# A hybrid decoder layer on eight cores: another order for the third phase of each step

## The chip, the cores and the metric

The kernel runs on one Trainium2 chip (trn2), on all of its eight cores. Each core takes two of the sixteen sequences, and no core waits for another. The metric is the time in device microseconds (us) of the slowest core. Inside a core five engines work side by side, each through its own list of instructions in order: TensorE (PE), ScalarE (ACT), VectorE (DVE), GpSimd (POOL) and SyncE (SP), which only issues DMAs here. They meet at semaphores.

## What is computed

One layer. The input is normalised and goes through one projection of 2,636 columns. Its result feeds two branches, an attention with chosen keys and a state-space mixer. Both are joined by the out-projection, normalised and added to the input, and a squared-ReLU MLP with its own two norms follows.

```
u = rms_norm(h, norm_pre_mix[i])
proj = u @ w_in[i]
q, k, v, qi, ki, wi, z, xbc, dt = jnp.split(proj, offsets, axis=-1)
ki = layer_norm(ki, k_idx_ln_w[i], k_idx_ln_b[i])
attn = sparse_attention(q, k, v, qi, ki, wi, rel_bias)   # top 256 keys by an indexer's score
ssd = ssd_mixer(z, xbc, dt, ...)                          # conv of 4 taps, SiLU, chunked scan, gated norm
mix = jnp.concatenate([attn, ssd], axis=-1) @ w_out[i]
h = h + rms_norm(mix, norm_post_mix[i])
f = rms_norm(h, norm_pre_mlp[i]) @ w_mlp_up[i]
f = jnp.square(jax.nn.relu(f)) @ w_mlp_down[i]
h = h + rms_norm(f, norm_post_mlp[i])
```

x is (16, 2048, 1024) in float32, with 8 attention heads and 8 mixer heads of 64, and 4,096 columns in the MLP.

## The kernel before

A core's 4,096 tokens are cut into 16 pairs of two tiles of 128 tokens; pair p is 0 to 15, and pairs 0 to 7 are the first sequence. Work is cut into stages, each a name, a pair and a number. The list `order` (L467 to L492) holds all stages, and every engine walks through that one list, doing its own part of each stage and skipping those in which it has none. So the list fixes the order on every engine at once, and a stage that an engine has to wait for holds everything behind it on that engine. `weave` mixes two lists evenly.

A step p of the loop has three phases for pairs 1 to 15:

- First phase: the indexer's scores (I) of pair p woven with the MLP's up-projection (U) of pair p-2 and the first half of the mixer's scan (X) of pair p-1. DVE adds up the scores (L1269).
- Then stage T puts 26 rounds of bisection for the 256th largest score on DVE (L1302 to L1311), closed by the mask (L1323). It runs beside the second and third phases. T is left out for the first pair of each sequence.
- Second phase: attention (AT) of pair p-1 and the down-projection (D) of pair p-2, the scan's second half, and the norm of the input (AN) and the step sizes (SN).
- F, the last norm of pair p-2: ACT reads the four result banks of D, twice over (L1165, L1173), POOL adds (L1485, L1487), and SP stores the output (L1639) and loads the residual for the next pair (L1586). SP waits there for POOL, and everything later in its list waits with it.
- Third phase, `s_third(p, p-1, p+1)`. Its stages:
  - S0 and S1, convolutions for the tokens (L705, banks 0 and 1 of PSUM half `al`); S2 the one for B (L717, bank 2); S3 and S4 (L729, banks 3 and 0). On ACT the results of S0 to S3 are all read in S3, with SiLU (L1035 to L1046), and that of S4 in S4. S5 makes the cumulative sums and the product of B and C (L736 to L743; ACT L1052 to L1062).
  - X19, the last turning of the scan's output (L803; it borrows bank 2 of `al`; ACT L1107, L1111).
  - A0 and A1, turnings of the normed input (L575, banks 0 and 1 of half `be`; ACT L922). A2 to A12, eleven blocks of the input projection: A2, A3 the queries (banks 2, 3; ACT L929), A4 keys and raw index keys (bank 0; ACT L935, L939), A5 index queries (bank 1), followed on PE by a centring product (L600) that needs what ACT wrote in L939, A6 to A9 the convolution's input (ACT L953), with the variance product (L610) in A7 and its logarithm and exponential (L958, L960) on ACT, A10 the values (bank 2; ACT L974 to L979), A11 and A12 the gate (banks 0 and 1; ACT L984).
  - O0 to O3, the out-projection (L818, all four banks of `be`). The norm of its result hangs on O3 on ACT (L1123 to L1132, one token tile after the other) and on POOL (L1470, L1473). O4, the next norm, is ACT's alone (L1138 to L1146). O20 and O21 turn its result (L828, banks 2 and 3; ACT L1152).

PE waits for `b_free[bank]` before it writes a bank of `be`, and for `a_free[bank]` in `al`: the semaphore of whoever read it last. After D, `b_free` of banks 0 and 1 is the first evacuation of F (L1173, tile 0), and that of banks 2 and 3 the second.

Weights come in blocks of 512 KB (`wblk`, L1606) through a ring of five buffers. SP loads them in the order in which stages take them, at most four ahead of the stage it stands at. The blocks of F's successors beyond the fourth are issued only when SP has got past F. In pairs 0 and 1 SP, DVE and POOL still convert the weights themselves (W, C).

A6 on ACT also waits for a small copy on POOL (L1373) that needs S0 to S4 of the pair before.

Of the kernel before, what the change touches and what calls it, by code (L numbers as in the profile page):

```python
# [128 lines left out]
def weave(a, b):  # L129

    out, i, j = [], 0, 0
    while i < len(a) or j < len(b):
        if j >= len(b) or (i < len(a) and i * len(b) <= j * len(a)):
            out.append(a[i])
            i += 1
        else:
            out.append(b[j])
            j += 1
    return out


def build(nseq=2, nt=16):
# [281 lines left out]
    def cut(stage, p, n):  # L424
        return [(stage, p, k) for k in range(n)] if 0 <= p < NP else []

    def first(p):
        return p == 0
# [19 lines left out]
    def at_before_idx(p):  # L448
        return p - 1 if first(p) else p - 2

    def s_mix(po, pa):
        o, a, t = cut("O", po, 5), cut("A", pa, 13), cut("O2", po, 2)
        return o[0:4] + a[2:9] + o[4:5] + a[9:12] + t[0:1] + a[12:13] + t[1:2]

    def s_third(ps, po, pa):

        return (cut("S", ps, 4) + s_X(po, 19, 20) + cut("A", pa, 2) + cut("S", ps, 6)[4:5]
                + weave(cut("S", ps, 6)[5:6], s_mix(po, pa)))

    def s_X(p, lo, hi):  # L460
        return cut("X", p, 20)[lo:hi]
# [6 lines left out]
    for p in range(NP + 2):  # L468
        at = len(order)
        pa = p + 1 if p + 1 < NP and not first(p + 1) else -1  # L470
        up, dn = cut("U", p - 2, 16), cut("D", p - 2, 16)
        if first(p) or p >= NP:
            order += weave(s_AT(p - 1), weave(up, s_X(p - 1, 0, 10)) + weave(dn[0:8], s_X(p - 1, 10, 19))
                           + cut("AN", p, 2) + dn[8:16])
            order += cut("F", p - 2, 1) + s_third(-1, p - 1, p if p < NP else -1)
            order += s_I(p) + cut("T", p, 1) + cut("AN", pa, 2) + cut("SN", p, 1) + s_third(p, -1, pa)
        else:
            order += weave(weave(s_I(p), up), s_X(p - 1, 0, 10)) + cut("T", p, 1)
            both = weave(s_AT(p - 1), dn)
            h = len(both) // 2  # L480
            order += weave(both[0:h], s_X(p - 1, 10, 19))
            order += weave(both[h:], cut("AN", pa, 2) + cut("SN", p, 1))
            order += cut("F", p - 2, 1) + s_third(p, p - 1, pa)

        if p == 0:
            order[at:] = start(order[at:])
        elif p == 1:
            n = order.index(("T", 1, 0))
            order[at:n] = weave(order[at:n], cut("W", 0, NW + 3)[14:])
            n = order.index(("T", 1, 0))  # L490
            m = order.index(("S", 1, 0))
            order[n + 1:m] = weave(order[n + 1:m], cut("C", 0, 18))  # L492
# [1207 lines left out]
```

## Time and profile before

| | us |
|---|---|
| median of 3 runs | 2896.64 |
| lowest and highest | 2891.55, 2935.21 |
| the profiled execution | 2886.81 |
| its span, first to last instruction of the slowest core | 2885.3 |
| spans of the eight cores | 2867.4 to 2885.3 |
| PE, PE's weight loads, DVE busy | 2220.3 (77%), 1362.1 (47%), 1903.9 (66%) |
| ACT, POOL busy | 1546.7 (54%), 1150.2 (40%) |

The profiled execution is one of its own, beside the three runs. A busy PE is not a PE at its peak, since matmuls are pipelined. The time that matters is the one between the last instruction that sets a stage free and the first that uses it, so the rows below are mostly of one third phase, that of step 3, which starts 576.0 us into the span.

### The profile page before, as it was taken

How to read it: one execution, taken by the hardware profiler on the slowest of the kernel's cores; microseconds unless marked ns; L12 is line 12 of the kernel's file. 1: busy time of each engine (PE TensorE's matmuls, PEld its weight loads, DVE VectorE, ACT ScalarE, POOL GpSimd, SP SyncE). 2: the span in 40 equal slices, each digit the busy share in tenths (PEclk: the TensorE clock that was granted, in tenths of full speed). 3: DMA queues.
4: the chain of work that ended last, by engine and by line, in shares of the span. 5: the costliest groups of instructions: out<-in, count | busy, mean ns of one | idle time of the engine just before them, and what ended most of it. 6: DMA issues, size and time to landing. Idle time of an engine off the chain costs nothing.

```text
span 2885.3 us, 46660 instructions; the slowest of 8 cores (2867.4 to 2885.3 us)
## 1 busy us (share of the span) xinstructions
PE 2220.3 (77%) x14629; PEld 1362.1 (47%) x14629; DVE 1903.9 (66%) x3147; ACT 1546.7 (54%) x2771; POOL 1150.2 (40%) x916
## 2 busy tenths in 40 slices
PE   1553788978788887878878798989788787882967
PEld 0331546464554635436346465556463634531525
DVE  1128275878889999998005466687989999998000
ACT  3234456565665656555555555566566555543541
POOL 1015344445372513615236363636262433612533
PEclk9875899999898998989989899999999999996989
DMA  9889965555454535436346656565463534421446
GB/s 287 277 272 190 204 217 191 197 187 183 164 169 161 183 117 176 139 127 204 108 140 197 212 176 212 176 212 176 169 196 133 195 120 161 146 95 66 139 153 212
DMA packets 159634, 507.61 MB, mean 176 GB/s; under 512 B 15521, under 2 KB 45217, under 8 KB 156322
## 3 DMA queue, kind: packets, MB, share of 16 engines
q1 hardware_dynamic: 148354, 489.42, 51.9%
q0 software_dynamic: 11040, 15.21, 3.4%
q8 instruction: 124, 2.03, 0.3%
q14 instruction: 116, 0.95, 0.1%
HBM read 480.45 MB, written 42.99 MB: 181 GB/s over the span
## 4 chain that ended last, share of the span: by engine, by line
DVE 34%; PE 32%; ACT 11%; issue 9%; DMA 6%; POOL 4%; SPq 2%; DVEq 1%; ACTq 0%; POOLq 0%
DVE arena L1302 21%; PE be L853 8%; DVE arena L1269 6%; PE be L840 6%; PE be L565 5%; PE be L818 3%; PE al L676 2%; DVE arena L1309 2%; DMA arena<-wblk 2%; DMA arena<-x 2%; DVE arena L1305 2%; PE al L692 2%; DVE arena L1311 1%; PE al L673 1%; SPq L1606 1%
## 5 line engine op out<-in xcount | busy, mean ns | idle before, releaser
L1302 DVE TENSOR_SCALAR_CACHE_REDUCE arena<-arena 128x384 int8<-128x384 f32 (+6 forms) x728 | 1045.6, 1473 | 0.8 <-issue 0.8
L1269 DVE SCALAR_TENSOR_TENSOR arena<-arena 128x512 f32<-128x512 f32 (+3 forms) x320 | 363.6, 1145 | 361.5 <-ACT arena L999 338.2
L840 PE MATMUL be<-arena 128*128 128x256 bf16 x4096 | 497.7, 280 | 14.1 <-ACT arena L1159 6.6
L853 PE MATMUL be<-arena 128*128 128x512 bf16 x2048 | 489.7, 387 | 5.5 <-DMA arena<-wblk 5.0
L1012 ACT ACTIVATE arena<-al 128x1024 bf16<-128x1024 f32 x272 | 278.0, 1022 | 375.8 <-PE al L676 243.4
L1479 POOL TENSOR_TENSOR arena<-arena 128x512 bf16<-128x512 f32 x256 | 309.9, 1217 | 386.8 <-ACT arena L1159 386.2
L840 PEld LDWEIGHTS be<-arena 128*128 128x128 bf16 x4096 | 400.4, 100 | 94.6 <-issue 37.6
L565 PE MATMUL be<-arena 128*128 128x256 bf16 x2048 | 272.7, 300 | 108.7 <-ACT arena L1132 89.7
L853 PEld LDWEIGHTS be<-arena 128*128 128x128 bf16 x2048 | 204.2, 100 | 253.2 <-issue 28.5
L565 PEld LDWEIGHTS be<-arena 128*128 128x128 bf16 x2048 | 218.8, 108 | 164.1 <-issue 117.2
L1159 ACT ACTIVATE arena<-be 128x512 f32<-128x512 f32 x256 | 152.6, 597 | 179.2 <-PE be L840 164.1
L673 PE MATMUL al<-arena 64*128 64x512 bf16 x544 | 109.5, 396 | 149.4 <-ACT arena L1012 116.7
L1462 POOL TENSOR_TENSOR arena<-arena 128x512 bf16<-128x512 f32 x32 | 40.6, 1269 | 407.9 <-ACT arena L1021 407.9
L1309 DVE TENSOR_TENSOR arena<-arena 128x2 f32<-128x2 f32 x364 | 144.4, 397 | 65.1 <-DVE arena L1305 65.1
L999 ACT ACTIVATE arena<-al 128x1024 f32<-128x1024 f32 (+3 forms) x160 | 143.5, 898 | 80.4 <-DVE arena L1269 79.8
L692 PE MATMUL al<-arena 128*128 128x512 bf16 x544 | 169.3, 394 | 3.3 <-ACT arena L1012 3.3
L676 PE MATMUL al<-arena 128*128 128x512 bf16 x544 | 171.2, 397 | 0.0
L673 PEld LDWEIGHTS al<-arena 64*128 64x128 bf16 x544 | 28.8, 93 | 255.4 <-issue 254.5
L1305 DVE SCALAR_TENSOR_TENSOR arena<-arena 128x2 f32<-128x2 f32 x364 | 118.6, 326 | 39.6 <-DVE arena L1302 1.8
L818 PE MATMUL be<-arena 128*128 128x512 bf16 x512 | 128.8, 415 | 6.0 <-ACT arena L1107 5.9
L1311 DVE TENSOR_TENSOR arena<-arena 128x2 f32<-128x2 f32 x364 | 106.3, 292 | 39.8 <-DVE arena L1309 2.4
L1470 POOL TENSOR_TENSOR arena<-arena 128x1024 f32<-128x1024 f32 x32 | 75.1, 2346 | 143.0 <-ACT arena L1132 143.0
(183 smaller groups left out, 3190.1 us busy)
## 6 DMA issues: line engine op xcount, KB each, us to landing
arena<-wblk SPq DMA_DIRECT2D x752, 512.0 KB, 4.6
arena<-x SPq DMA_DIRECT2D x64, 512.0 KB, 4.8
arena<-w_up SPq DMA_DIRECT2D x16, 1024.0 KB, 12.1
out<-arena SPq DMA_DIRECT2D x32, 512.0 KB, 3.0
arena<-w_in SPq DMA_DIRECT2D x8, 1408.0 KB, 14.5
wblk<-arena SPq DMA_DIRECT2D x16, 512.0 KB, 12.3
wblk<-w_down POOLq DMA_DIRECT2D x16, 512.0 KB, 50.0
wblk<-arena POOLq DMA_DIRECT2D x8, 704.0 KB, 14.2
```

The lines of the kernel that those rows point to most:

```text
L565: mm = e.matmul(out=bb(bank)[:, col:col + 256], lhsT=wv[:, kc, c0:c0 + 128], rhs=uT[:, kc, :], start=(kc == 0), stop=(kc == 7))
L676: mm = e.matmul(out=ab(g), lhsT=negm[:, a, j * 128:(j + 1) * 128], rhs=I4, start=False, stop=(i - j > 1))
L692: mm = e.matmul(out=ab(2 + g), lhsT=v1[:, tile_at(j - 1), 64 * g:64 * g + 128], rhs=E_sb[n % 2][:, g, :], start=(j == 1), stop=(j == i + 1))
L818: mm = e.matmul(out=bb(2 * a + nh), lhsT=mixT[:, 4 * cg + c4, a * 128:(a + 1) * 128], rhs=w[:, c4, :], start=(cg == 0 and c4 == 0), stop=( ...
L840: mm = e.matmul(out=bb(k % 2)[:, f * 256:(f + 1) * 256], lhsT=wv[:, kc, f * 128:(f + 1) * 128], rhs=hnT[:, kc, :], start=(kc == 0), stop=( ...
L853: mm = e.matmul(out=bb(2 * a + nh), lhsT=aT[:, 4 * fg + f4, a * 128:(a + 1) * 128], rhs=w[:, f4, :], start=(fg == 0 and f4 == 0), stop=(fg ...
L1012: e.activation(out=flat(E_sb[n % 2]), in_=ab(0, 2), func=AF.Exp, scale=0.125).then_inc(a_E, 1)
L1269: e.scalar_tensor_tensor(out=Sc, in0=rr[n % 2][:, half, 0:wd], scalar=wI[p % 2][:, a, h:h + 1], in1=pert[:, c:c + wd] if h == 0 else Sc, o ...
L1302: e.tensor_scalar(out=junk8[:, a, 0:n], in0=S2[:, a, 0:n], scalar1=thr[:, a:a + 1], scalar2=None, op0=ALU.is_ge, op1=ALU.add, accum_out=cn ...
L1305: e.scalar_tensor_tensor(out=uw, in0=cnt, scalar=float(topk) - 0.5, in1=wtab[:, :, k], op0=ALU.is_ge, op1=ALU.mult).then_inc(v_uw, 1)
L1309: e.tensor_tensor(out=thr, in0=uw, in1=thp, op=ALU.add).then_inc(v_th, 1)
L1479: e.tensor_tensor(out=aT[:, 2 * k:2 * k + 2, :].rearrange("p a b -> p (a b)"), in0=r32[k % 2], in1=r32[k % 2], op=ALU.mult).then_inc(o_aT, 1)
```

## The change

The body of `s_third` is replaced, and `s_mix` with it. Nothing is computed otherwise; only the order of the stages changes, on all engines.

```diff
-    def s_mix(po, pa):
-        o, a, t = cut("O", po, 5), cut("A", pa, 13), cut("O2", po, 2)
-        return o[0:4] + a[2:9] + o[4:5] + a[9:12] + t[0:1] + a[12:13] + t[1:2]
-
     def s_third(ps, po, pa):
 
-        return (cut("S", ps, 4) + s_X(po, 19, 20) + cut("A", pa, 2) + cut("S", ps, 6)[4:5]
-                + weave(cut("S", ps, 6)[5:6], s_mix(po, pa)))
+        s, o, a, x = cut("S", ps, 6), cut("O", po, 5), cut("A", pa, 13), s_X(po, 19, 20)
+        return (a[0:2] + s[0:2] + x + a[2:4] + o[0:4] + s[2:4] + a[4:7] + s[4:5] + a[7:9] + o[4:5] + a[9:11]
+                + s[5:6] + a[11:13] + cut("O2", po, 2))
```

Written out for a middle pair:

```
before  S0 S1 S2 S3 X19 A0 A1 S4 S5 O0 O1 O2 O3 A2 A3 A4 A5 A6 A7 A8 O4 A9 A10 A11 O20 A12 O21
after   A0 A1 S0 S1 X19 A2 A3 O0 O1 O2 O3 S2 S3 A4 A5 A6 S4 A7 A8 O4 A9 A10 S5 A11 A12 O20 O21
```

## Rows read from the trace of the kernel before

**Rows 1.** The page's chain of work that ended last, by engine.

```profile
DVE 34%; PE 32%; ACT 11%; issue 9%; DMA 6%; POOL 4%; SPq 2%; DVEq 1%; ACTq 0%; POOLq 0%
```

**Rows 2.** Timeline (start us, us, engine, line, count, [idle before, releaser]): DVE begins the next scores.

```profile
634.00 1.62 DVE L1269 SCALAR_TENSOR_TENSOR arena<-arena 128x512 f32<-128x512 f32 x2 [6.75 <-ACT arena L999]
...
790.80 1.62 DVE L1269 SCALAR_TENSOR_TENSOR arena<-arena 128x512 f32<-128x512 f32 x2 [1.52 <-ACT arena L999]
...
962.13 3.19 DVE L1269 SCALAR_TENSOR_TENSOR arena<-arena 128x512 f32<-128x512 f32 x2
...
1952.36 1.62 DVE L1269 SCALAR_TENSOR_TENSOR arena<-arena 128x512 f32<-128x512 f32 x2 [7.57 <-ACT arena L999]
...
2109.93 1.62 DVE L1269 SCALAR_TENSOR_TENSOR arena<-arena 128x512 f32<-128x512 f32 x2 [0.69 <-ACT arena L999]
```

**Rows 3.** Timeline of PE, end of step 5's third phase: the next scores' first product.

```profile
954.13 0.39 PE L651 MATMUL al<-arena 64*128 64x512 bf16 x2
```

**Rows 4.** Waits over the whole span (us, times, longest).

```profile
PE be L565 <- ACT arena L1132: 89.7, 14, 6.7
...
PE al L673 <- DVE arena L1323: 32.7, 1, 32.7
```

**Rows 5.** Timeline of PE through the third phase of step 3.

```profile
576.02 0.39 PE L705 MATMUL al<-arena 128*128 128x128 bf16 x4
...
579.90 0.40 PE L717 MATMUL al<-arena 128*128 128x128 bf16 x4
...
581.85 1.05 PE L729 MATMUL al<-arena 128*128 128x256 bf16 x8
585.78 0.59 PE L803 MATMUL al<-arena 128*128 128x128 bf16 x4 [2.87 <-ACT arena L1038]
...
591.12 0.38 PE L743 MATMUL al<-arena 128*128 128x128 bf16 x4 [1.37 <-ACT arena L1046]
591.46 7.07 PE L818 MATMUL be<-arena 128*128 128x512 bf16 x32
604.88 9.31 PE L565 MATMUL be<-arena 128*128 128x256 bf16 x64 [6.35 <-ACT arena L1132]
...
628.45 0.61 PE L828 MATMUL be<-arena 128*128 128x128 bf16 x8 [3.68 <-ACT arena L979]
...
634.15 3.66 PE L840 MATMUL be<-arena 128*128 128x256 bf16 x32
```

**Rows 6.** Windows (PE busy, clock granted to it, DMA share, GB/s): after the longest wait.

```profile
604.80:608.40 3.60, 3.52 (x17) 0.50 0.02 5
```

**Rows 7.** Timeline of ACT through the same phase.

```profile
580.62 2.12 ACT L1173 ACTIVATE arena<-be,arena 128x1024 f32<-128x1024 f32 x2
582.76 1.28 ACT L1035 ACT_TABLE_LOAD   x1
...
586.45 0.85 ACT L1046 ACTIVATE arena<-al,arena 128x256 bf16<-128x256 f32 x2
...
603.51 1.11 ACT L1132 ACTIVATE arena<-be,arena 128x1024 f32<-128x1024 f32 x1
...
612.82 0.38 ACT L939 ACTIVATE arena<-be 128x256 f32<-128x256 f32 x1
...
621.38 1.05 ACT L1138 ACTIVATE arena<-arena 128x1024 bf16<-128x1024 f32 x1
...
628.11 0.19 ACT L979 ACTIVATE arena<-be 128x16 f32<-128x16 f32 x1
...
632.77 1.04 ACT L999 ACTIVATE arena<-al 128x1024 f32<-128x1024 f32 x1
```

**Rows 8.** Timelines of POOL and of SP's queue: F ends, weight loads begin.

```profile
589.19 2.35 POOL L1487 TENSOR_TENSOR arena<-arena 128x1024 f32<-128x1024 f32 x1
...
592.51 56.19 SPq L1606 DMA_DIRECT2D arena<-wblk  x23
```

**Rows 9.** DMA issues at 592.51 alone: count, KB each, us to landing.

```profile
arena<-wblk SPq DMA_DIRECT2D x1, 512.0 KB, 5.8
```

**Rows 10.** Windows, as rows 6: step 1's stretch while weights are converted.

```profile
246.00:300.00 54.00, 25.54 (x143) 0.61 1.01 169
```

## The prediction

> **What bounds the kernel now.** I read the page's chain first: DVE holds 34% of it and PE 32% [rows 1], so the kernel has stretches of both kinds, and a shorter or longer third phase counts only in those where PE sets the pace. To tell them apart I looked on DVE's timeline at each place where the next scores begin, right after a third phase. Where DVE sat idle before it, until ACT's L999, the third phase came last; where it did not, the bisection did. In step 3 DVE idled 6.75 us, in step 4 1.52 us, in step 5 not at all, and there PE had been ready at 954.13, 8.0 us before DVE at 962.13 [rows 2, 3]. Steps 6 and 7 are as step 5. In the second sequence the idle times are 7.57 us at step 11 and 0.69 at step 12, and none after [rows 2]. Step 15 is followed by a wait of 32.7 us of PE for the mask [rows 4], which swallows anything. So the steps that count are 1, 2, 3, 4 and 8, 9, 10, 11, 12; steps 5, 6, 7, 13, 14, 15 are covered, by 8 us or more for a loss, fully for a gain.
>
> Then I went through one third phase on PE's timeline. From 576.02 to the up-projection at 634.15 it takes 58.1 us and has four waits: 2.87 us of X19 for SiLU's read of bank 2, 1.37 of S5, 6.35 of A2 for the norm of the out-projection (14 times in the run, 89.7 us) and 3.68 of O20 for the values' evacuation [rows 4, 5]. After the 6.35 us PE runs at a granted clock of 0.50, its lower level of 1.2 GHz: 16 matmuls in 3.52 us [rows 6], against 3.66 for 32 of the same shape at full clock [rows 5]. One weight block is thus 1.8 us on PE.
>
> **What the change does, step by step, in step 3.** The same matmuls, activations and DMAs are issued; what changes is which wait ends last.
>
> *A0 first.* A0 writes a bank that D filled, so it waits for F's first copy. F's copies run 580.62 to 582.74, so the first is out at 581.7 [rows 7]. Before, 5.8 us of S0 to S3 covered F; now PE stands from 576.0 to 581.7. A0 and A1 take 1.1 to 1.9 us (16 turnings; X19's four take 0.59 at most, eight of O20 0.61 [rows 5]). S0 and S1 take 3.9 (576.02 to 579.90), X19 0.6, A2 and A3 3.6, O0 and O1 3.5 (half of 7.07) [rows 5]: 581.7 + 1.9 + 3.9 + 0.6 + 3.6 + 3.5 = 595.2. X19's old wait is gone, since it no longer follows S2 in its bank.
>
> *The blocks behind F.* SP is at most four blocks ahead when it stops at F, and now these four are A2, A3, O0 and O1 instead of O0 to O3. POOL ends F at 591.5 and the first weight load leaves at 592.51 [rows 8]. It lands 5.8 us later, at 598.3 [rows 9], behind the residual's load. Before, that was A2's block, wanted at 604.9; now it is O2's, wanted at 595.2 or soon after. PE stands about 3 us, and whatever the clock cost after the first stall lies inside that wait. O2 and O3 then end at 598.3 + 3.5 = 601.8. Before, O3 ended at 598.5 (591.46 + 7.07). Call the end of O3 e: it is **3.3 us later**. Bounds: 0 to 5 us, from a load that lands as fast as PE wants it to one that trails the residual by another 1.7.
>
> *The norm and what ACT does behind it.* Before, ACT finished both copies of the norm at 604.6, which is e + 6.1 [rows 5, 7]. Now PE does S2 and S3 meanwhile (1.95 and 1.05 us [rows 5]) and A4 needs only tile 0's copy, at e + 3.2. A4 and A5 end at e + 6.8. That is the gain for which A2's wait of 6.35 goes. But on ACT S3's block now stands between the norm and A4: a table load of 1.28 and six activations, 582.76 to 587.30, 4.5 us [rows 7]. It starts at e + 6.1 and ends at e + 10.6. Only then come L935 and L939 (0.65 together by their 0.38 each, overlapped [rows 7]), e + 11.3. PE's centring product in A5 waits for L939, and PE being in order, A6, S4, A7 wait behind it: a **new wait of 4.5 us**. Together with the 3.2 us in which nothing is lost, the old 6.35 has shrunk to 4.5, and part of it is paid in clock as before.
>
> *From there to the end.* PE: L600 0.5, A6 1.8, S4 1.05, A7 1.8, L610 0.5 make 5.6, e + 16.9. A stand of 2.87 to 6.35 us was followed by low clock before [rows 6], so I add 1.5 (0 to 1.8, one block at half clock): e + 18.4. ACT then needs the other table for the logarithm, 1.28 (before, the table was still there), plus, by the 0.38 to 0.6 that reads of such tiles take, about 0.9 for L958 and L960 and 1.5 for A8's evacuation and the index keys: e + 22.1. From O4's start to the values' evacuation it is 621.38 to 628.30, 6.9 us [rows 7]: e + 29.0. O20 waits for that still; A11 and A12 do not cover it, because PE is done with them near e + 27. Old O20 stood 3.68, new about 2. Behind it ACT has S5's four small reads (1.3), the gate (1.1), two turned tiles (1.0 each, as L999's 1.04 for the same size [rows 7]) and then L999 (1.0): e + 34.4. Before, L999 ended at 633.81, e + 35.3. So after e the new order wins **0.9 us**, or 2.4 with no clock loss. For PE the up-projection follows the second turned tile and half of the scan's first product, e + 35.1 (before 634.15, e + 35.6).
>
> Sum for DVE's next scores: +3.3 - 0.9 = +2.4; for PE's up-projection +3.3 - 0.5 = +2.8. I take **+2.7 us a step**, with bounds of -2 (no late block, no clock loss) and +6 (the load later by 1.7, a whole block more at low clock).
>
> *A rule of the skill.* ACT's switch of tables took 1.28 us here [rows 7]. The Trainium skill (ScalarE: Activation LUTs, "What ACT_TABLE_LOAD costs") puts every switch to another set at about 2.66 us with the drain. Two switches that were covered now lie on the path, so by that figure each step would lose 2.8 us more than by the row; this is an estimate from that page, and the row is used.
>
> *Steps 0 and 1.* Here the DMA engines are saturated (share 1.01 [rows 10]) and the order of block loads counts more than PE. In step 1 there is no F, A2, A3, O0 and O1 are in the ring early, and the loads behind start as soon as A2 is done rather than after O0, some 9 us sooner by my estimate. Part returns when the converted weights are waited for. I take -4 (0 to -9). Step 0 has no out-projection: 0 (-3 to +5).
>
> **Sum.** Step 1: -4. Steps 2 and 3: 2 x 2.7. Step 4: 2.7, as DVE already waits for it. Steps 8 to 11: 4 x 2.7. Step 12: 2.7, as it too waited for ACT (0.69). Covered steps: 0. That is 8 x 2.7 - 4 = +17.6, so 2886.8 + 17.6 = 2904 against the profiled execution. The median of the runs is 9.8 above that execution; I add about half of this, 5, and predict **2909 us**.
>
> **Rivals.**
> 1. *The two new stalls are smaller than I work out.* O2's block is there in time (another order in the queue), and the clock doesn't fall in A5's stand. Then a step gives -2 + 0.9, about -1 to 0, and with step 1 the time is 2886 to 2897: no change. For it: the load row is of one issue. Against it: SP's stop at F is in the code. Chance 0.25.
> 2. *The gain is whole.* The phase's groups go through other banks while ACT reads the old ones. The Trainium skill (Perfetto Trace Analysis, "Matmuls") says that independent groups should rotate through banks so that evacuations overlap; this order does so more. If A2's 6.35, X19's 2.87, S5's 1.37, O20's 3.68 and 3.5 of low clock all went and only A0's 5.7 came, a step would win 12, but steps 3 and 11 at most 6.8 and 7.6, 4 and 12 1.5 and 0.7 [rows 2]: 4 x 12 + 16.6 + 4 = 69, so 2820 to 2830. Against it: ACT's list holds SiLU's 4.5 us ahead of A4 whatever the banks. Chance 0.06.
> 3. *The ends turn against it.* PE stands three times in 30 us, and if the clock stays at 0.50 from A0 to A7, the work from O2 to A7 (3.5 + 3 + 3.6 + 5.6 = 16 us, less what the waits hide) costs up to 9 more a step: 8 x (2.7 + 8) - 4 = 82, so 2970. It decides from 7.8 us a step on. Chance 0.05.
> 4. My forecast, a loss of 1 to 5 us a step: 0.64.
>
> **Chances and range.** About 2% (58 us) is what a measurement of this kernel can tell from no change. Faster by more: 0.05 (rival 2). Slower by more: 0.05 (rival 3). Within: 0.90. For 8 in 10 the range takes rival 1's low end and my upper bound of 6 a step (44 us), so 2880 to 2945.
>
> **What would show it.** After: PE idle about 5.7 us before the first L575, until L1173; a wait of L818 for `wblk` of 2 to 4 us at O2; no wait of A2 for L1132; a new wait of 4 to 5 us before L600 for L939; O20 still behind L979, by 1 to 3 us; DVE's idle before L1269 in steps 3 and 11 of 8 to 11 us. If L600's wait is missing, ACT's order was read wrongly; if the wait for `wblk` is missing, the ring was. A time under 2870 would mean that PE's saved waits were not taken up by these two.

## The result: 1.1% slower, twice the loss forecast

| | before | changed |
|---|---|---|
| profiled execution, us | 2886.81 | 2924.76 |
| its span, us | 2885.3 | 2923.2 |
| ratio to before, with 95% interval | 1 | 1.0111 (1.0074 to 1.0149) |
| mean clock granted to TensorE, over the cores | 0.902 to 0.908 | 0.887 to 0.891 |

Two of the changed kernel's four runs were disturbed on one half of the chip, which lifts their plain median to 2995.27 us; the ratio leaves such runs out, and all that follows goes by it or by profiled executions. The change is slower, clear of noise and inside the 2% that I had called "no change". The forecast loss was 17.6 us on the profiled execution (22 in the figure given, 2909); measured are 38.

The chain of the changed kernel's page, against [rows 1]:

```profile
PE 35%; DVE 24%; ACT 15%; issue 9%; DMA 9%; POOL 5%; SPq 2%; DVEq 0%; ACTq 0%; POOLq 0%
```

DVE's share fell from 34% to 24%: more of the run is now paced by PE, ACT and the DMAs. The third phase of step 3 on PE's timeline, against [rows 5]; the line numbers of the kernel are three lower than before. D ends at 578.7 here, at 576.0 there.

```profile
584.38 1.86 PE L572 MATMUL be<-arena 128*128 128x128 bf16 x16 [5.70 <-ACT arena L1170]
...
594.22 3.62 PE L815 MATMUL be<-arena 128*128 128x512 bf16 x16
603.11 6.04 PE L815 MATMUL be<-arena 128*128 128x512 bf16 x16 [5.28 <-DMA arena<-wblk]
...
612.57 3.65 PE L562 MATMUL be<-arena 128*128 128x256 bf16 x32 [0.58 <-ACT arena L1129]
620.62 1.19 PE L597 MATMUL be<-arena 128*128 128x256 f32 x2 [4.40 <-ACT arena L936]
621.61 3.62 PE L562 MATMUL be<-arena 128*128 128x256 bf16 x16
...
639.39 1.05 PE L825 MATMUL be<-arena 128*128 128x128 bf16 x16 [2.50 <-ACT arena L976]
...
642.36 0.58 PE L753 MATMUL be<-arena 128*128 128x512 bf16 x1 [1.59 <-ACT arena L1149]
642.74 1.91 PE L756 MATMUL be<-arena 128*128 128x128 f32 x8
644.44 0.63 PE L753 MATMUL be<-arena 128*128 128x512 bf16 x1
644.87 1.41 PE L756 MATMUL be<-arena 128*128 128x128 f32 x8
646.12 3.66 PE L837 MATMUL be<-arena 128*128 128x256 bf16 x32
```

Top to bottom: A0 stands 5.70 us behind F. O2 waits 5.28 us for its block and then takes 6.04 us with O3, where 16 such matmuls took 3.62 just before. A4 hardly waits for the norm. The centring product of A5 waits 4.40 us for the raw keys. O20 waits 2.50 for the values. The last wait, 1.59 us for the turned tiles, isn't in the rows of before. There the scan's first product did not wait at this place and its second one 0.26 us:

```profile
631.50 0.39 PE L756 MATMUL be<-arena 128*128 128x512 bf16 x1
631.73 1.05 PE L759 MATMUL be<-arena 128*128 128x128 f32 x8
633.04 0.38 PE L756 MATMUL be<-arena 128*128 128x512 bf16 x1 [0.26 <-ACT arena L1152]
633.26 1.05 PE L759 MATMUL be<-arena 128*128 128x128 f32 x8
```

From the scan's first product to the up-projection it was 2.65 us before (631.50 to 634.15) and is 3.76 now (642.36 to 646.12).

ACT's timeline of the same phase, against [rows 7], shows why A5's product waits:

```profile
614.15 1.11 ACT L1129 ACTIVATE arena<-be,arena 128x1024 f32<-128x1024 f32 x1
615.28 1.28 ACT L1032 ACT_TABLE_LOAD   x1
...
618.97 0.85 ACT L1043 ACTIVATE arena<-al,arena 128x256 bf16<-128x256 f32 x2
...
619.95 0.42 ACT L936 ACTIVATE arena<-be 128x256 f32<-128x256 f32 x1
...
628.58 1.28 ACT L955 ACT_TABLE_LOAD   x1
...
632.33 1.04 ACT L1135 ACTIVATE arena<-arena 128x1024 bf16<-128x1024 f32 x1
...
642.99 1.06 ACT L996 ACTIVATE arena<-al 128x1024 f32<-128x1024 f32 x1
```

The SiLU block lies between the norm's end at 615.26 and the raw keys at 620.37. The load of O2's block, on SP's timeline and then alone among the DMA issues (us to landing), against [rows 8, 9]:

```profile
595.02 83.55 SPq L1603 DMA_DIRECT2D arena<-wblk  x31
```
```profile
arena<-wblk SPq DMA_DIRECT2D x1, 512.0 KB, 8.0
```

It left where I had put it, 16.3 us after the end of D, as it does on all eight cores, but landed after 8.0 us and not 5.8. Both figures are of one core each, the slowest of its execution: over the eight cores the same load took 5.5 to 7.2 us before (median 6.2) and 5.8 to 8.0 now (median 6.7). Windows of the changed kernel (PE, PE's weight loads, DVE, ACT, POOL busy; granted clock, DMA share, GB/s) at O2 and O3 and behind A5's product, against [rows 6]:

```profile
603.10:609.20 6.10, 6.09 (x20) 2.39 (x20) 5.34 (x15) 0.00 (x0) 0.00 (x0) 0.59 0.92 334
...
620.60:625.00 4.40, 4.38 (x18) 3.06 (x19) 4.19 (x7) 0.91 (x3) 1.64 (x1) 0.50 0.00 0
```

PE is granted 0.50 of its clock behind A5's product, its lower level of 1.2 GHz, and 0.59 on average at O2 and O3, so it ran most of that stretch at the lower level too.

**Where the 38 us are.** I cut each step at four points of the timelines: end of D, end of O3, end of the raw keys' evacuation, and DVE's first instruction on the next scores. The stretch that leads to the end of D begins at the scores that closed the step before, so a whole step goes from scores to scores. Medians over the eight cores, changed minus before, summed over the eight steps 2 to 4 and 8 to 12:

| stretch | sum, us | a step | forecast a step |
|---|---|---|---|
| end of D to end of O3 | +34.2 | +4.3 | +3.3 |
| O3 to the raw keys | -29.2 | -3.7 | -3.5 (14.8 to 11.3) |
| raw keys to the next scores | +13.3 | +1.7 | +2.6 |
| scores of the step before to the end of D | +13.2 | +1.7 | 0 |
| whole step, scores to scores | +32.4 | +4.0 | +2.7 (2.4 for DVE, 2.8 for PE) |

By steps, as the shift of DVE's first instruction on the scores (medians again): steps 0 and 1 gave back 5.6 and 3.0 us; steps 2 to 4 lost 15.8; the covered steps 5 to 7 lost 6.1; steps 8 to 12 lost 15.9; 13, 14 and the rest 7.6; and 1.5 were there before the first third phase. Together 38.3.

### The profile page after: what moved, and what is told of

Read it like the earlier page. It is cut to its first block, busy times and chain, and to the rows that moved or that the text cites. A ratio compares the mean times of both kernels' runs of the same rounds, so it can differ in the third digit from the quotient of the medians.

```text
span 2923.2 us, 46661 instructions; the slowest of 8 cores (2899.9 to 2923.2 us)
## 1 busy us (share of the span) xinstructions
PE 2247.0 (77%) x14629; PEld 1377.2 (47%) x14629; DVE 1897.7 (65%) x3147; ACT 1546.7 (53%) x2771; POOL 1147.1 (39%) x916
## 4 chain that ended last, share of the span: by engine, by line
PE 35%; DVE 24%; ACT 15%; issue 9%; DMA 9%; POOL 5%; SPq 2%; DVEq 0%; ACTq 0%; POOLq 0%
DVE arena L1299 13%; PE be L850 9%; PE be L837 8%; DVE arena L1266 6%; DMA arena<-wblk 4%; PE al L673 3%; DMA arena<-x 2%; PE be L562 2%; PE be L815 2%; PE al L689 2%; PE al L670 2%; ACT arena L1009 2%; PE be L756 2%; POOL arena L1482 1%; POOL arena L1484 1%
## 5 line engine op out<-in xcount | busy, mean ns | idle before, releaser
L1266 DVE SCALAR_TENSOR_TENSOR arena<-arena 128x512 f32<-128x512 f32 (+3 forms) x320 | 370.1, 1165 | 390.6 <-ACT arena L996 367.3
L837 PE MATMUL be<-arena 128*128 128x256 bf16 x4096 | 504.0, 282 | 12.1 <-DMA arena<-wblk 5.7
L837 PEld LDWEIGHTS be<-arena 128*128 128x128 bf16 x4096 | 403.3, 101 | 94.7 <-issue 34.4
L850 PEld LDWEIGHTS be<-arena 128*128 128x128 bf16 x2048 | 203.7, 100 | 253.5 <-issue 27.8
L562 PE MATMUL be<-arena 128*128 128x256 bf16 x2048 | 283.6, 305 | 18.0 <-ACT arena L1129 8.1
L1306 DVE TENSOR_TENSOR arena<-arena 128x2 f32<-128x2 f32 x364 | 135.9, 373 | 64.8 <-DVE arena L1302 64.8
L815 PE MATMUL be<-arena 128*128 128x512 bf16 x512 | 128.7, 411 | 36.7 <-DMA arena<-wblk 25.9
L572 PE MATMUL be<-arena 128*128 128x128 bf16 x256 | 30.0, 306 | 159.0 <-ACT arena L1170 86.4
## 6 DMA issues: line engine op xcount, KB each, us to landing
arena<-w_up SPq DMA_DIRECT2D x16, 1024.0 KB, 11.7
wblk<-arena SPq DMA_DIRECT2D x16, 512.0 KB, 12.3
```

Of the source, the lines that this page charges most:

```text
L562: mm = e.matmul(out=bb(bank)[:, col:col + 256], lhsT=wv[:, kc, c0:c0 + 128], rhs=uT[:, kc, :], start=(kc == 0), stop=(kc == 7))
L815: mm = e.matmul(out=bb(2 * a + nh), lhsT=mixT[:, 4 * cg + c4, a * 128:(a + 1) * 128], rhs=w[:, c4, :], start=(cg == 0 and c4 == 0), stop=( ...
L837: mm = e.matmul(out=bb(k % 2)[:, f * 256:(f + 1) * 256], lhsT=wv[:, kc, f * 128:(f + 1) * 128], rhs=hnT[:, kc, :], start=(kc == 0), stop=( ...
L850: mm = e.matmul(out=bb(2 * a + nh), lhsT=aT[:, 4 * fg + f4, a * 128:(a + 1) * 128], rhs=w[:, f4, :], start=(fg == 0 and f4 == 0), stop=(fg ...
L1266: e.scalar_tensor_tensor(out=Sc, in0=rr[n % 2][:, half, 0:wd], scalar=wI[p % 2][:, a, h:h + 1], in1=pert[:, c:c + wd] if h == 0 else Sc, o ...
```

## The experiments

Twelve kernels ran. Ratios are to the kernel before, on the same chip. The last columns are the stretches of the table above, summed over the same eight steps.

| run | profiled, us | ratio (95%) | D to O3 | O3 to keys | keys to scores | scores to D | step |
|---|---|---|---|---|---|---|---|
| the change | 2924.8 | 1.0111 (1.0074 to 1.0149) | +34.2 | -29.2 | +13.3 | +13.2 | +32.4 |
| e1_sp_late | 2905.6 | 1.0039 (1.0020 to 1.0058) | +20.9 | -29.2 | +12.3 | +14.3 | +15.3 |
| e2_silu_early | 2930.7 | 1.0143 (1.0092 to 1.0194) | +40.0 | -47.8 | +22.7 | +18.9 | +32.4 |
| e3_both | 2920.4 | 1.0113 (1.0083 to 1.0144) | +36.6 | -48.1 | +23.0 | +20.3 | +29.4 |
| e4_cover | 2957.6 | 1.0232 (1.0189 to 1.0275) | +46.9 | -29.3 | +14.8 | +18.1 | +50.1 |
| e5_late_cover | 2878.8 | 0.9931 (0.9907 to 0.9955) | -12.2 | -29.2 | +20.6 | +3.0 | -19.0 |
| e6_before_late | 2888.4 | 1.0011 (0.9983 to 1.0039) | -0.8 | +0.1 | +1.2 | -1.2 | -1.2 |
| e7_end | 2935.7 | 1.0148 (1.0128 to 1.0168) | +35.1 | -29.2 | +33.8 | +3.3 | +46.2 |
| e8_warm | 2924.0 | 1.0115 (1.0090 to 1.0141) | +42.9 | -29.2 | -1.9 | +20.8 | +32.4 |
| e9_tail | 2835.9 | 0.9851 (0.9779 to 0.9924) | -12.9 | -29.3 | +11.7 | +0.1 | -32.8 |
| e10_warm_a5 | 2919.6 | 1.0057 (1.0029 to 1.0084) | +36.4 | -29.3 | +0.9 | +17.1 | +24.4 |
| e11_front_tail | 2853.3 | 0.9870 (0.9814 to 0.9927) | -36.9 | -0.9 | +13.7 | +8.7 | -16.6 |
| e12_a0_alone | 2961.1 | 1.0201 (1.0141 to 1.0261) | +41.0 | -2.8 | +3.6 | +9.1 | +49.7 |

### Is it the late block or A0's stand?

```diff
--- changed, e1_sp_late (SyncE alone)
-            if st == "F":
+            if st == "F" and p + 1 < NP:
+                held = p
+            if (st == "O" and k == 0 and held >= 0) or (st == "F" and p + 1 == NP):
+                f = held if st == "O" else p
...
```

> The changed kernel with one edit on SyncE alone: it handles F (store of the output, load of the residual) only when it reaches O0 of the same step, after the block loads that belong there, so that O2, O3 and A4 are asked for before the residual. Theory 1 (O2's block is late because SyncE stops at F): PE's wait for wblk before L815, 5.28 us in step 3, falls under 1 us, and the half clock behind it goes too, so O3 ends 5 to 7 us earlier after the end of D; 8 steps give about 40 us, so 2885 us, the time of before. Theory 2 (what costs is the stand of A0 behind F and the low clock that follows it): that stand is untouched, the time stays at 2915 to 2930 us.

2905.6 us, 19 below the change, where 40 were expected. The wait for the block did go, but the low clock behind A0's stand came into the open, as rows of PE's timeline in step 3 show (its granted clock is 0.50 from 586.4 to 592.4, and A2 and A3 take 4.38 us where 32 such matmuls take 3.66 at the full clock):

```profile
584.33 1.86 PE L572 MATMUL be<-arena 128*128 128x128 bf16 x16 [5.70 <-ACT arena L1170]
...
592.45 4.38 PE L562 MATMUL be<-arena 128*128 128x256 bf16 x32
596.67 7.07 PE L815 MATMUL be<-arena 128*128 128x512 bf16 x32
```

O0 to O3 run in 7.07 us without a stop. O3 ends 25.4 us after D in step 3 (median of the cores), 27.8 with the late block, 22.3 before. So the late block is worth 13.3 us over the eight steps (34.2 to 20.9), and I put the 20.9 that remain down to A0's place, which e5 and e12 below test: the first reading named one of two causes that lie over each other.

```diff
--- changed, e4_cover (order)
-        return (a[0:2] + s[0:2] + x + a[2:4] ...
+        return (s[0:2] + a[0:2] + x + a[2:4] ...
```

> The changed kernel with S0 and S1 ahead of A0 and A1, so that 3.9 us of PE's work cover F's first copy again. Theory 1: PE's stand behind F falls from 5.7 to 2 us, but O2 can't start before its block is there, so the end of O3 and the time stay within 6 us of the changed kernel (2918 to 2930 us). Theory 2 (stand of A0 and the low clock after it): 4 us a step over 8 steps come back, 2890 to 2895 us.

Outside both: 2957.6 us, ratio 1.0232. That the cover doesn't bring O3 forward is as theory 1 has it, since the block comes when it comes. But a PE that is ready sooner stands longer:

```profile
597.64 1.45 PE L571 MATMUL be<-arena 128*128 128x128 bf16 x16 [1.90 <-ACT arena L1169]
...
616.46 6.35 PE L814 MATMUL be<-arena 128*128 128x512 bf16 x16 [6.58 <-DMA arena<-wblk]
```

A0's stand fell from 5.70 to 1.90 and O2's grew from 5.28 to 6.58, and now O2 and O3 run at the low clock in all eight steps (5.3 to 5.8 us for the two), where in the changed kernel they did in some (3.6 to 5.3). O2 starts only 0.1 us a step later after the end of D than in the changed kernel, but the two take 1.1 us longer (medians of the six cores whose records of the out-projection are complete). That is 8.6 of the 12.7 us by which D to O3 grew. Of the 33 us between the two profiled executions the eight steps hold 17.7. Besides, step 8's stretch from the scores to the end of D grew by 7.4 us in this run (1.1 in the change, but 8.5 in e12 and 6.7 in e8 below); that part I can't explain.

```diff
--- changed, e5_late_cover: both edits, SyncE's of e1 and the order of e4
```

> The changed kernel with SyncE handling F after the block loads of O0, and with S0 and S1 ahead of A0 and A1. Theory 1 (the load of O2's block is what comes last before O2, so a cover for F counts only once that load is early): now the cover counts, PE's stand behind F falls from 5.7 to 2 us, O3 ends 3 to 4 us earlier than without the cover, 6 to 8 steps give 20 to 30 us below the 2904 us of that edit alone: 2875 to 2885 us. Theory 2 (a cover for F costs, as it did by 30 us where SyncE stopped at F): 2925 us or more.

2878.8 us, 0.9931: faster than both kernels, in the range that theory 1 gave. The same cover that cost 33 us above (2924.8 to 2957.6) brings 27 here (2905.6 to 2878.8). With the block early, D to O3 is 21.3 us in step 3.

```diff
--- before, e6_before_late: SyncE's edit of e1 in the kernel before
```

> The kernel before with the SyncE edit alone: F's store and residual load after the block loads of O0. Theory 1 (SyncE's stop at F costs only where a block is wanted soon behind it): in the order of before the fifth block is wanted 12 us after it is asked for, so nothing changes, 2885 to 2900 us. Theory 3 (the edit is a gain of its own, by less crowding of the DMA engines): 20 us less, as it gave in the changed kernel, 2870 us.

Ratio 1.0011, no stretch moved by more than 1.2 us over eight steps. SyncE's stop at F costs nothing in the order of before; it became a cost through the new order.

### One part of the change alone

```diff
--- before, e12_a0_alone (order)
-        return (cut("S", ps, 4) + s_X(po, 19, 20) + cut("A", pa, 2) + cut("S", ps, 6)[4:5]
+        return (cut("A", pa, 2) + cut("S", ps, 4) + s_X(po, 19, 20) + cut("S", ps, 6)[4:5]
```

> The kernel before with one part of the change alone: A0 and A1 at the front, ahead of S0 to S3. O0 to O3 keep their early block loads. Theory 1: PE stands 5.7 us behind F with nothing to hide it, and X19 still waits for SiLU's read of its bank; 4 to 6 us a step, 2925 to 2940 us. Theory 7 (the place of A0 alone is harmless, and the changed kernel loses only by the late block): 2890 to 2900 us.

2961.1 us, 1.0201, 21 us beyond theory 1's range; 8.5 us of what it loses are step 8's unexplained stretch. Theory 7 is ruled out. The waits of PE in its third phase of step 3 (total, times, longest):

```profile
PE be L565 <- ACT arena L1132: 6.4, 1, 6.4
PE be L575 <- ACT arena L1173: 5.7, 1, 5.7
PE be L828 <- ACT arena L979: 2.8, 1, 2.8
```

In the order of before, A0 at the front costs 41.0 us over eight steps from D to O3, with its 5.7 us stand added to the waits of before. So A0's place is the change's dear part. What pays for it in the changed kernel is the stretch from O3 to the keys (-29.2 there, -2.8 here); that this comes of O0 to O3 standing ahead of S2, S3 and A4 is my reading of the timeline, as no run had that part alone.

### Would SiLU ahead of the norm take the new wait away?

```diff
--- changed, e2_silu_early (order)
-        return (a[0:2] + s[0:2] + x + a[2:4] + o[0:4] + s[2:4] + ...
+        return (a[0:2] + s[0:2] + x + a[2:4] + s[2:4] + o[0:4] + ...
```

> The changed kernel with S2 and S3 ahead of O0 instead of behind O3, on all engines; so ScalarE does the SiLU block (4.5 us with its table load) during the out-projection. Theory 1: the wait of PE before the centring product (4.40 us in step 3) goes, A4 waits about 3 us for tile 0 of the norm instead, S2 and S3 (3 us) lie inside the wait for O2's block, so the end of O3 moves by 0 to 1 us and the stretch from O3 to the next scores gets 3 to 4 us shorter; 8 steps give 25 to 30 us, so about 2895 us. Theory 2 (stand of A0 and clock): no wait that it names is touched, 2915 to 2930 us.

> Both edits, F's DMAs on SyncE after those of O0, and S2 and S3 ahead of O0. Theory 1: both gains, with S2 and S3 no longer hidden by a wait for a block: 6 to 8 us a step below the changed kernel where PE sets the pace, steps 3 and 11 held by VectorE's bisection to what is idle there: about 2870 us, below before. Theory 2: 2915 to 2930 us.

Both miss: 2930.7 and 2920.4 us. The wait before the centring product did go, and O3 to the keys is 48 us shorter over eight steps than before, 18.6 shorter than in the change. The other three stretches give it back (in e2 5.8, 9.4 and 5.7 us more than in the change): A4 waits 4.7 us for the norm in step 3, O20 3.5 us for the values. ACT pays at the norm itself:

```profile
614.54 0.20 ACT L1119 ACTIVATION_READ_ACCUMULATOR arena<-be 128x1 f32 x1
614.81 1.28 ACT L1122 ACT_TABLE_LOAD   x1
616.11 0.29 ACT L1122 ACTIVATE arena<-arena 128x1 f32<-128x1 f32 x1
616.49 0.20 ACT L1125 ACTIVATE arena<-arena 128x1 f32<-128x1 f32 x1
616.84 1.11 ACT L1128 ACTIVATE arena<-be,arena 128x1024 f32<-128x1024 f32 x1
```

SiLU's table is in place when the norm wants the logarithm, so there is a load ahead of the norm and one more ahead of S4. Grouped by line, e2's loads are these, against two lines of 16 and 15 in the change:

```profile
L1031 ACT ACT_TABLE_LOAD x16 | 20.5, 1283 | 0.3
...
L954 ACT ACT_TABLE_LOAD x15 | 19.2, 1283 | 0.5 <-PE be L606 0.2
L1122 ACT ACT_TABLE_LOAD x15 | 19.2, 1283 | 1.1
L1042 ACT ACT_TABLE_LOAD x15 | 19.2, 1283 | 0.3
```

That is 30 more. The Trainium skill (ScalarE: Activation LUTs, "Table sets: the hidden batching unit") says to group activations by set; this run agrees, with two more switches of 1.28 us in each step. And S2 and S3 in front push O0 back by their own 3 us, which the late block hid less than I thought (D to O3 +40.0 against +34.2).

### What does the low clock cost?

16 matmuls whose results are overwritten were added where PE stands: in e8 before O2 (into bank 3 of `al`) and before the centring product, in e10 only there.

```diff
--- changed, e10_warm_a5 (e8_warm has the same loop before O2 as well)
-                pe.wait_ge(a_kiraw, p + 1)
                 pe.wait_ge(*b_free[2])
+                if p > 2:
+                    for _ in range(16):
+                        e.matmul(out=bb(2), lhsT=ident_bf, rhs=I4, start=True, stop=True)
+                pe.wait_ge(a_kiraw, p + 1)
```

> The changed kernel with 16 matmuls of 128x512 added in each of two stands of PE, before O2 (into a bank that is free then) and before the centring product of A5; their results are overwritten. It keeps PE at work while it waits. Theory 1 (part of the loss is PE's half clock behind the two stands): in steps 3 and 8 to 11 O2 and O3 take 3.6 us rather than up to 6, A6 1.9 rather than 3.6; 2 to 3 us a step, 2900 to 2908 us. Theory 5 (the clock costs nothing, as the chain runs over DMA and ScalarE): 2922 us or more.

> The changed kernel with the 16 added matmuls only in the stand before A5's centring product. Before O2 they had held back O2 itself where its block was there sooner. Theory 1 (half clock behind this stand costs about 1.8 us a step): from the key's evacuation to the next scores 23.5 us become 21.5, 8 steps give 12 to 16 us, so 2908 to 2914 us. Theory 5 (it costs nothing): 2922 to 2930 us.

e8 as a whole is as slow as the change (1.0115), which looks like theory 5. The stretches say otherwise: O2 and O3 took 3.6 us in all eight steps, but the added work held O2 back (D to O3 +42.9 against +34.2), while keys to scores fell by 15.2 us (+13.3 to -1.9), 1.9 a step. e10 keeps only that: A6 takes 1.91 us in step 3 where it took 3.62, keys to scores falls by 12.4, and the ratio is 1.0057 (1.0029 to 1.0084) against 1.0111 (1.0074 to 1.0149). The profiled execution, 2919.6 us, lies between the two theories' ranges; the runs behind the ratio go from 2906.8 to 2919.6 us with a median of 2910.3, which is theory 1's. About half a per cent is what the low clock behind A5's stand cost. Scores to D takes 3.9 us of the 12.4 back (+13.2 to +17.1), and the intervals overlap between 1.0074 and 1.0084, so the size is less sure than the direction.

### The end of the phase

```diff
--- changed, e7_end (order)
-                + s[5:6] + a[11:13] + cut("O2", po, 2))
+                + s[5:6] + a[11:12] + t[0:1] + a[12:13] + t[1:2])
```

> The changed kernel with the end of the phase as before: O20 ahead of A12 and O21 behind it. Theory 1: the first turned tile is evacuated under A12, so PE's wait for L1149 before the scan's product (1.59 us in step 3) goes, but O20's wait for the values' evacuation grows by the 1.8 us of A12; 0 to 1 us a step, 2912 to 2925 us. Theory 4 (the longer stretch from the next scores to the end of D, some 2 us a step, comes from this end of the phase): 2 us a step over 13 steps, 2895 to 2900 us.

2935.7 us, 1.0148, a little slower than the change and against both. The stretch from the scores to the end of D does fall as theory 4 wanted (+13.2 to +3.3), because PE begins the up-projection 0.2 us behind DVE's first instruction again, and not 1.9 as in the change. But both now begin later: the same time, and more, comes back ahead of the scores (keys to scores +13.3 to +33.8), since O20 now waits 4.3 us for the values, with A12 behind it. From the keys to the up-projection it is 26.3 us in step 3, against 25.5 in the change and 22.1 before. So the end of the phase is where the time lies, but this order doesn't win it.

### A better tail

```diff
--- e5, e9_tail (order)
-        ... + s[2:4] + a[4:7] + s[4:5] + a[7:9] + o[4:5] + a[9:11] + s[5:6] + a[11:13] + cut("O2", po, 2))
+        ... + s[2:4] + a[4:5] + s[4:5] + a[5:6] + s[5:6] + a[6:11] + o[4:5] + a[11:13] + cut("O2", po, 2))
--- e9, e11_front_tail (order)
-        return (s[0:2] + a[0:2] + x + a[2:4] + o[0:4] + s[2:4] + a[4:5] + ...
+        return (s[0:2] + a[0:2] + x + o[0:4] + s[2:4] + a[2:5] + ...
```

> The kernel with SyncE's late F and the cover (S0 and S1 first), and besides S4 ahead of A5, S5 ahead of A6, A9 and A10 ahead of O4. Theory 6 (behind the key's evacuation the pace is ScalarE's list: its idle time while it waits for the halo copy behind S4, a table load for the logarithm, the values behind O4's 6 us): ScalarE does S4 and S5 in what was its idle time, A6 no longer waits for the halo, and O20 no longer for the values. From the key's evacuation to the next scores 23.3 us become 19 to 20; steps 2 and 8 to 10 win 3 to 4 us each, 3 and 11 what VectorE leaves: about 2855 to 2862 us. Rival (PE's matmuls set the pace there): 2872 to 2880 us, as without it.

> As the run with the new tail, but O0 to O3 directly behind X19, ahead of A2 and A3. Theory 1: the norm on ScalarE starts 3.6 us sooner, S2, S3, A2 and A3 lie beside it and beside SiLU, and the stand before the centring product goes, since PE has 3.6 us more to do in it. From D's end to the key's evacuation 4 to 5 us less than with A2 and A3 ahead: about 2835 us, VectorE's bisection then being the pace in more steps, so 2830 to 2850. Rival (A2 now waits for tile 1 of the norm, 6.1 us after O3, so the stand only moves): within 5 us of the run with the new tail.

e9 is the fastest kernel of the study: 2835.9 us profiled, 0.9851 (0.9779 to 0.9924), though its runs spread more than the others'. It is 19 us below theory 6's range, and not for theory 6's reason alone. Its keys to scores is 21.2 us in steps 2, 9 and 10, where e5 had 23.3 to 23.6 and 19 to 20 were expected. Of the 31 us between the median core of e5 and that of e9, the eight steps hold 14, and another 14 have arisen by the end of step 1, where weights are still converted; why this order saves them there no run tells. PE's waits in a phase are these (total, times, longest):

```profile
PE al L725 <- ACT arena L1031: 2.8, 1, 2.8
PE be L824 <- ACT arena L1142: 2.7, 2, 2.4
PE be L571 <- ACT arena L1169: 1.9, 1, 1.9
```

The wait for the raw keys and that for the values are gone, and S4 now waits 2.8 us for SiLU to free its bank. Steps 3, 4, 11 and 12 could hardly gain more: DVE goes from the bisection straight into the next scores there, but for 1.7 us on one core in step 11. e11 brings O3 forward by 3 us more a step, but A2 then waits for the norm (3.5 us in the profiled core), and O3 to the keys gives it back (-29.3 to -0.9). The stand only moved, as the rival said. In numbers both miss: 2853.3 us profiled lies 3 us above theory 1's range and 17 above e9, where the rival allowed 5; the ratio, 0.9870, is not told from e9's.

## Why the prediction was wrong, point by point

The waits were found where they were forecast, but for the 1.59 us before the scan's product, which was not; two sizes were off, and two stretches were put at nothing without a look at what paces them. From 17.6 us forecast to the 38 measured the differences are +7.8 (D to O3), -1.2 (O3 to the keys), -7.5 (keys to scores), +10.8 (scores to D, of which the forecast had some 0.3 a step), +13.7 (covered steps), -4.6 (steps 0 and 1) and +1.5 (before the first third phase).

- **A0's stand.** Forecast 5.7, measured 5.70 in step 3. In steps 2, 10 and 11 A0 starts 5.7 us after the end of D too, but 7.9 in steps 4 and 12, 10.6 in step 8 and 4.3 in step 9 (medians). Its low clock is hidden in the next wait only where there is one, see the next point.
- **The block behind F: mis-sized.** The step "lands 5.8 us later", with O2 and O3 in 3.5 us behind it, failed. On the profiled core the load took 8.0 us, and O2 and O3 ran mostly at the low clock behind the wait, 6.04 for 3.5. Over the cores whose records are complete, O2 starts 23.2 us after D (forecast 22.3) and the two take 5.3, so the low clock is the larger part. In step 3 the end of O3 moved by 5.5 us and not 3.3; over the eight steps by 4.3. In steps 4, 9 and 12 the block was nearly in time, and the low clock behind A0's stand took its place: from A0 to O0 it was 13.3 to 13.7 us there, against 9.9 to 10.0 in steps 3, 10 and 11 (medians). Ten of PE's waits for a block in L815 make 25.9 us in all.
- **The norm and the new wait.** Forecast 11.3 us from O3 to the raw keys, measured 11.2; forecast a wait of 4.5, measured 4.40. That SiLU stands on ACT between the norm and the keys was read from the list and held.
- **From the keys to the scores.** Forecast 23.1 us (34.4 - 11.3), measured 23.0 to 24.0. Here the 1.5 us for the low clock were about right: e10 takes 1.6 away by itself. So end of D to next scores was forecast at +2.4 a step and measured at +2.3 ((34.2 - 29.2 + 13.3) / 8). That this agrees is luck: D to O3 was put 1.0 too small and keys to scores 0.9 too large.
- **The end of the phase: a step that failed.** "For PE's up-projection +3.3 - 0.5" had the up-projection 0.7 us behind the scores' first instruction, before 0.3. It came 1.7 to 2.5 us behind it (0.1 to 0.4 before; in steps 4 and 12 PE was ahead then). Both turned tiles are now evacuated last, and the scan's two products behind them ran at a granted clock of 0.56, the 1.1 us more seen above. I then took one number for both, where PE's own loss is the larger. It shows as +1.7 a step from the scores to the end of D. From the first block of the up-projection on, nothing more is lost: to the end of D it is 92.1 us before and 92.0 now behind step 3, 101.6 in both behind steps 4 and 12, and 1.4 more over the eight steps together.
- **"Covered steps: 0": the step that failed most.** I had asked only whether DVE reached the next scores late. But DVE is not what sets the pace inside the scores; they are woven with the up-projection. In pair 13 (windows over the scores' stretch on the slowest core of each execution, columns as above) before and after:

```profile
2109.90:2150.70 40.80, 37.63 (x329) 29.02 (x328) 33.59 (x26) 25.67 (x48) 36.69 (x27) 1.00 0.66 207
```
```profile
2146.50:2189.10 42.60, 40.04 (x335) 30.75 (x333) 32.95 (x27) 26.03 (x48) 35.59 (x27) 0.96 0.63 198
```

  DVE is busy 33.6 of 40.8 us and 33.0 of 42.6, POOL 36.7 and 35.6, PE 37.6 and 40.0: PE is the busiest, and the only one of the three whose busy time grew with the stretch (its clock was 0.96 for 1.00). How far PE is ahead of DVE when the scores begin goes with the stretch's length. In pair 5 the up-projection begins 1.5 us ahead of the scores before, 1.7 behind in the change and 3.3 ahead in e9, and from the first score to the bisection it is 43.0, 46.4 and 42.1 us (medians over the cores). In pair 13 it begins 0.6 ahead, 1.7 behind and 3.6 ahead, with 44.0, 46.3 and 42.0 us. So the lead of PE that I had taken for free cover was in use. In steps 5, 6, 7 and 13, 14 and the end 13.7 us were lost that I had put at nothing. Pairs 5, 6 and 7 make 6.7 us of longer scores against 6.1 lost in their steps; for the 7.6 of the second sequence the account is less full.
- **Steps 4 and 12** were taken as waiting for ACT, from 1.52 and 0.69 us of idle time on one core. Before, DVE had next to none (0.2 us at most) on six and on five of the eight cores, and with the change it had none on five and on all eight. The steps lost 3.8 and 2.2 us all the same.
- **DVE's idle time in steps 3 and 11.** Forecast 8 to 11 us, measured 9.9 and 8.1 (medians; 6.7 to 13.5 over the cores).
- **Steps 0 and 1.** Forecast 0 and -4, measured -5.6 and -3.0.
- **The rivals.** The whole gain (rival 2) failed for the reason given. The low clock (rival 3) was a real price, but not 8 us a step on top: in step 3 1.8 us at O2 and O3 (median), 1.6 behind A5's stand, and some 3.5 behind A0's stand in steps 4, 9 and 12, where no wait hid it. The Trainium skill (ScalarE: Activation LUTs, "What ACT_TABLE_LOAD costs") has about 2.66 us for a switch of table with the drain. That doesn't show here: in e2 the norm with a switch in it goes from L1119's last read at 614.54 to L1122's activation at 616.11, 1.57 us, and before, without one, from 599.54 to 599.83, 0.29 us, so a switch is 1.28.

## What to carry to other kernels

When an order is moved, ask of each weight block not only where PE wants it but where the issuing queue stands then: one block asked for behind a wait made a harmless stop cost 13 us, and a cover that was worth 27 us cost 33 with that stop in place. A phase that "is covered" by an engine is covered only if that engine sets the pace of the whole stretch behind it, so look at every engine's busy share there, and at who is ahead of whom when it begins, not only at idle time at the seam. And an in-order engine that reads results must take them in the order in which others wait: ACT's SiLU block ahead of one short key evacuation made PE stand 4.4 us in each step.

## What I had not expected of the hardware

PE's low clock costs more than the wait it follows would suggest: behind waits of 5.28 and 6.58 us, 16 matmuls of 512 columns took 6.04 and 6.35 us instead of 3.62. So a PE that was ready sooner for the same block ended the out-projection later. How long the low clock lasts behind one and the same stand differs between the cores of one execution: behind A0's 5.7 us in step 3 of the changed kernel it was 9.8 to 13.1 us from A0 to O0, with the same instructions. The 512 KB load behind F, issued at the same place, took 5.5 to 7.2 us over the eight cores before and 5.8 to 8.0 in the changed kernel, so the 5.8 and 8.0 us of one core each are mostly the spread between cores; what makes it no run here tells apart.
